# The first five rows of the second table fetched from place 17 on, into three further buffers

### Which function is being tuned?

```python
def peer_ffn(h, w_q, keys1, keys2, u_tab, v_tab):
    q = (hf @ w_q).reshape(tokens, PEER_HEADS, 2, PEER_HALF)
    s1 = jnp.einsum('thd,hnd->thn', q[:, :, 0], keys1)
    s2 = jnp.einsum('thd,hnd->thn', q[:, :, 1], keys2)
    ...  # top 16 of each half, then the top 16 of their 256 sums
    expert_id = jnp.take_along_axis(cand_id, pos, axis=-1)
    gate = jax.nn.softmax(top_score, axis=-1)
    def block(args):                    # 128 tokens, 128 experts each
        xb, idb, gb = args
        u_sel = u_tab[idb]
        act = jax.nn.gelu(jnp.einsum('tkd,td->tk', u_sel, xb), approximate=False)
        return jnp.einsum('tk,tkd->td', gb * act, v_tab[idb])

def hybrid_layer(x, ...):
    proj = rms_norm(x, norm1_g) @ w_in
    ...  # sb_o: stick-breaking attention; gdn_o: gated delta rule
    x = x + jnp.concatenate([sb_o, gdn_o], axis=-1) @ w_out
    return x + peer_ffn(rms_norm(x, norm2_g), peer_w_q, peer_keys1, peer_keys2, peer_u, peer_v)
```

### Which lines change?

The first five second-table rows are fetched at places 17 to 21, into the two last buffers of the ten and into three further ones that lie at 170, 174 and 84.5 KB; the three are used once. The next eight rows are fetched at places 29 to 36, and from the fourteenth on each at its place plus 36 as before, in ten buffers. The third of the further buffers is also the second of two cleared areas for weights, so that its clearing moves from place 16 to place 52, behind a wait for the use of the row; VectorE's wait for the clearing is counted for each area, and ScalarE waits for the use of the other two before it stages a projection there.

```diff
+V_ROWS = 10
+V_FIRST = [8, 9, 10, 11, 12]
+V_FIRST_AT, V_EARLY, V_EARLY_AT = 17, 8, 29
+def v_slots():
+    turns, out, last = {}, {}, {}
+    for n in range(PAIRS):
+        unused = [a for a in range(V_ROWS - 2) if a not in last]
+        if n < len(V_FIRST):
+            slot = V_FIRST[n]
+        else:
+            slot = unused[0] if unused else min(range(V_ROWS), key=lambda a: last[a])
+        turns[slot] = turns.get(slot, 0) + 1
+        out[n] = slot, turns[slot], last.get(slot, 0)
+        last[slot] = CONSUMED["v", n]
+    return out, last
+def v_steps():
+    at = {}
+    for n in range(PAIRS):
+        if n < len(V_FIRST):
+            step = V_FIRST_AT + n
+        elif n < len(V_FIRST) + V_EARLY:
+            step = V_EARLY_AT + n - len(V_FIRST)
+        else:
+            step = n + LAG
+        at.setdefault(step, []).append(n)
+    return at
...
-        v_row = [at(16 + 4 * i if i < 8 else 203 + 4 * (i - 8), D) for i in range(VB)]
+        v_row = [at(k, D) for k in [16 + 4 * i for i in range(8)] + [203, 207, 170, 174, 84.5]]
...
                 if free > 0:
                     pool.wait_ge(s["v_free"], free)
+                elif n == 2:
+                    pool.wait_ge(s["xss_rdy"], 2)
+                elif n == 4:
+                    pool.wait_ge(s["u_free"], 5)
+                elif n == len(V_FIRST):
+                    pool.wait_ge(*filled("q", 1, 1))
...
                 if n == UK // 2:
-                    pool.memset(zrows[0], 0.0)
+                    pool.memset(zrows[0], 0.0).then_inc(s["z_clear"], 1)
+                if n == UK + UK // 2 + 4:
+                    pool.wait_ge(s["v_free"], V_LAST[12])
                     pool.memset(zrows[1], 0.0).then_inc(s["z_clear"], 1)
-                if n == EARLY_AT:
-                    pool.wait_ge(*filled("q", 1, 1))
-                if EARLY_AT <= n < EARLY_AT + EARLY:
-                    gather_v(*divmod(n - EARLY_AT, UK))
-                if LAG + EARLY <= n < LAG + PAIRS:
-                    gather_v(*divmod(n - LAG, UK))
+                for m in V_AT.get(n, []):
+                    gather_v(*divmod(m, UK))
...
+                if g and u == 2:
+                    act.wait_ge(s["v_free"], max(V_LAST[10], V_LAST[11]))
...
-                        dve.wait_ge(s["z_clear"], 1)
+                        dve.wait_ge(s["z_clear"], k + 1)
```

More of the change, by code:

```diff
@@ L124 @@
 CONSUMED = consumed()
+V_ROWS = 10
[13 more added lines that the diff above has]
+    return out, last
+V_PLACES, V_LAST = v_slots()
+def v_steps():
[9 more added lines that the diff above has]
+    return at
+V_AT = v_steps()
 PAIR_KB = [130 + 8 * a for a in range(9)] + [48 + 8 * a for a in range(4)] + [16 + 8 * a for a in range(4)] + [203]
@@ L133, in pair_slots @@
     for a in range(5):
-        free[13 + a] = max(CONSUMED["v", n] for n in range(PAIRS) if n % 10 in (2 * a, 2 * a + 1))
+        free[13 + a] = max(V_LAST[2 * a], V_LAST[2 * a + 1])
     out, turns = {}, [0] * len(PAIR_KB)
@@ L447, in layer_kernel @@
         keysT = at(130, NS, NKEYS)
-        UB, VB = 8, 10
-        v_row = [at(16 + 4 * i if i < 8 else 203 + 4 * (i - 8), D) for i in range(VB)]
+        UB = 8
+        v_row = [at(k, D) for k in [16 + 4 * i for i in range(8)] + [203, 207, 170, 174, 84.5]]
         u_row = [at(48 + 4 * i, D) for i in range(UB)]
@@ L455, in layer_kernel @@
         first_row = [at(k, D) for k in (122, 126, 174, 80, 84, 170, 178, 182)]
-        EARLY, EARLY_AT = 8, 29
         zrows = [at(80, UK * ZG), at(84.5, UK * ZG)]
@@ L505, in layer_kernel @@
         u_in = [sem(f"u_in{i}") for i in range(UB)]
-        v_in = [sem(f"v_in{i}") for i in range(VB)]
+        v_in = [sem(f"v_in{i}") for i in range(len(v_row))]
         first_in = [sem(f"first_in{i}") for i in range(FIRST)]
@@ L566, in v_place @@
         def v_place(n):
-            return v_row[n % VB], v_in[n % VB], n // VB + 1, CONSUMED["v", n - VB] if n >= VB else 0
+            slot, turn_, free = V_PLACES[n]
+            return v_row[slot], v_in[slot], turn_, free
         def unit_rows(j):
```

### What did one profiled run look like?

The page is one execution under the profiler, slowest core; times in us unless marked ns, Lnnn a source line. Parts: engine busy times, 40 slices in busy tenths (PEclk is TensorE's granted clock), DMA queues, the critical chain, the costliest instruction groups (busy, mean ns, idle before and its releaser), DMA issues.

```text
span 1735.3 us, 16040 instructions
## 1 busy us (share of the span) xinstructions
PE 1358.9 (78%) x5094; PEld 698.9 (40%) x5094; DVE 1056.1 (61%) x2863; ACT 349.4 (20%) x776; POOL 779.0 (45%) x848
## 2 busy tenths in 40 slices
PE   8999989686767986885777868558787877788777
PEld 7766564332444653663222323012232333333233
DVE  5633368766753887776655765544564676666653
ACT  3322321211332222001101111011122222222221
POOL 3000025565665556665656666655443333334331
PEclk9999989898887888677879989689999998989999
DMA  4223638899997999998999998999999999999995
GB/s 172 74 98 122 254 100 273 337 412 386 392 369 287 338 393 391 359 327 341 411 403 410 393 363 336 376 418 417 419 421 422 421 421 422 421 421 422 421 422 232
DMA packets 130309, 599.37 MB, mean 345 GB/s; under 512 B 15920, under 2 KB 15920, under 8 KB 97456
## 3 DMA queue, kind: packets, MB, share of 16 engines
q0 software_dynamic: 115776, 536.92, 78.1%
q1 hardware_dynamic: 14256, 61.15, 9.3%
q10 hardware_dynamic: 192, 0.26, 0.0%
HBM read 596.18 MB, written 2.10 MB: 345 GB/s over the span
## 4 chain that ended last, share of the span: by engine, by line
PE 37%; DMA 29%; DVE 10%; another core or an unknown queue 9%; issue 8%; ACT 4%; POOL 2%; DVEq 1%; ACTq 0%; SPq 0%; POOLq 0%
DMA arena<-in_peer_uv,arena 20%; PE psum L1141 7%; DMA arena<-in_peer_v,arena 7%; PE psum L808 5%; PE psum L1122 5%; DVE arena L1878 4%; PE psum L1075 3%; PE psum L819 2%; PE psum L1056 2%; PE psum L940 1%; DVE arena L1523 1%; PE psum L933 1%; DMA arena<-in_peer_u,arena 1%; PE psum L859 1%
## 5 line engine op out<-in xcount | busy, mean ns | idle before, releaser
L1878 DVE CUSTOM_DVE_ANT_0 arena<-arena,psum 128x1024 f32<-128x1024 f32 x512 | 622.0, 1217 | 381.2 <-DMA arena<-in_peer_uv,arena 228.8
L1141 PE MATMUL psum<-arena 128*128 128x512 f32 x896 | 429.9, 637 | 100.0 <-ACT arena L1416 100.0
L732 POOL DMA_INDIRECT arena<-in_peer_u,arena x288 | 273.8, 951 | 361.6 <-PE psum L885 221.3
L744 POOL DMA_INDIRECT arena<-in_peer_v,arena x288 | 273.5, 950 | 222.4 <-PE psum L1122 101.3
L764 POOL DMA_INDIRECT arena<-in_peer_uv,arena x220 | 207.2, 942 | 324.5 <-PE psum L1141 282.7
L1141 PEld LDWEIGHTS psum<-arena 128*128 128x128 f32 x896 | 177.8, 203 | 355.2 <-issue 218.8
L1122 PE MATMUL psum<-arena 128*32 128x512 f32 x1152 | 231.4, 712 | 86.6 <-DMA arena<-in_peer_v,arena 57.6
L1122 PEld LDWEIGHTS psum<-arena 128*32 128x32 f32 x1152 | 41.3, 121 | 235.7 <-issue 130.0
L1416 ACT ACTIVATE arena<-arena 128x128 f32<-128x128 f32 x224 | 71.5, 390 | 304.3 <-DVE arena L1864 304.3
L808 PE MATMUL psum<-arena 128*128 128x512 f32 x256 | 123.8, 631 | 11.4 <-ACT arena L1291 4.2
L1075 PE MATMUL psum<-arena 128*128 128x512 f32 x224 | 102.7, 613 | 0.5 <-ACT arena L1344 0.5
(11 more groups left out here) (266 smaller groups left out, 1441.3 us busy)
## 6 DMA issues: line engine op xcount, KB each, us to landing
arena<-in_w_in SPq DMA_DIRECT2D x28, 1024.0 KB, 4.8
arena<-in_w_out SPq DMA_DIRECT2D x16, 512.0 KB
arena<-in_peer_w_q SPq DMA_DIRECT2D x16, 512.0 KB
arena<-in_peer_w_q SPq DMA_DIRECT2D x8, 1024.0 KB
arena<-in_peer_u,arena POOLq DMA_INDIRECT x292, 6.3
arena<-in_peer_v,arena POOLq DMA_INDIRECT x292, 21.5
arena<-in_peer_uv,arena POOLq DMA_INDIRECT x220, 27.5
arena<-in_x SPq DMA_DIRECT2D x4, 512.0 KB, 5.0
```

The lines of the kernel that those rows point to most:

```text
L732: pool.indirect_dma_start(row, None, u_d, bass.IndirectOffsetOnAxis(ap=eid[i % 2][:, c:c + 1], axis=0)).then_inc(landed, 16)
L744: pool.indirect_dma_start(row, None, v_d, bass.IndirectOffsetOnAxis(ap=eidT[k % (2 * PH // UH)][:, at_:at_ + 1], axis=0)).then_inc(landed, 16)
L1141: mm = pe.matmul(bank[y_bank[i][half]], diag_w[q % 2][:, j], row[:, D + half * 512:D + (half + 1) * 512], start=False, stop=c == SEL - 1, ...
L1878: dve.tensor_tensor_reduce(row, row, h2p[i], 1.0, 0.0, ALU.mult, ALU.add, dots[:, c:c + 1]).then_inc(s["u_free"], 1)
```

### What were the times without the change?

| | |
|---|---|
| median of 3 runs | 1738.68 us (1729.88 to 1743.5) |
| profiled execution, its own time | 1737.02 us |
| its span | 1735.3 us |
| busy: PE, DVE, POOL, ACT | 1358.9, 1056.1, 779.0, 349.4 us |
| moved by the DMA engines | 599.37 MB, mean 345 GB/s |
| chain that ended last, by engine | PE 37%, DMA 29%, DVE 10%, another core or an unknown queue 9%, issue 8% |

### What did the forecast say?

Limits in turn: VectorE's first-table dot products from about 272 to 298 us, full DMA engines from 336 us. Of at most 6 us gained, 3 to 4 came off 1738.7, giving 1735 us, 8 times in 10 between 1723 and 1745.

### What happened to the run time?

Change in run time: +1.3%.

The changed kernel took 1753.29 us, the median of 10 runs (1738.41 to 1759.95). The kernel before, run beside it, took 1737.12 us (10 runs, 1716.37 to 1755.29). The ratio is 1.0128, with a 95% interval of 1.0079 to 1.0177: slower by 1.3%. Ratios here leave out the runs that lie more than 1.5% above the fastest of the same kernel, so they can differ from what the medians say, either way. By medians the change is 16.2 us (0.9%) slower, by plain means of all runs 14.4 us. The profiled execution of the change, 1765.37 us, lies above all its timed runs, so the losses read from it are larger than the typical ones.

What follows compares the result with a forecast made beforehand.

Steps and rivals of the forecast that it cites:

- the sum: From 336 us five fewer issues, 6.2 us, and no 3.83 us wait; at most 6 us gained, 3 to 4 expected.
- no work added, and the fetches fit: From 272 to 298 us, 6.0 us of free transfer time is what the five moved rows need; the work stays equal.
- GpSimd had nearly caught up, as forecast: At places 17 to 28 GpSimd falls behind by at most about 3.5 us, and has caught up by place 29.
- that GpSimd saves 6.2 us of issues and a wait of 3.83 us from 336 us on: At 336 us, with DMA full, GpSimd saves both, so weights land sooner; at most 6 us gained.
- only a small reduction of the gain: TensorE's order sets when rows become free, so of at most 6 us gained only 3 to 4 were counted.
- that the moved clear and its wait cost nothing: The second clear, moved behind a wait for five consumed rows, costs nothing, since the ring waited for the same count.
- The rival forecast: Late first-table rows stop VectorE by 3 to 4 us, earlier queued transfers lengthen a later wait; end near 1744 us.

Runs made afterwards that it cites:

- the early fetches alone: The change with rows 5 to 7 back at places 34 to 36 and 8 to 12 at 44 to 48, its buffers kept: 1754.13 us against 1735.28 before, ratio 1.0136.

### Why was the prediction wrong?

**The outcome.** Forecast were 1735 us and a 0.90 chance of a change within 1%; the kernel took 1753.29 us against 1737.12, 16.2 us more by medians, ratio 1.0128. The cause isn't the early fetch. It is the new buffer arrangement of the first lap: thirteen buffers instead of ten, the waits that go with them, and the clear that had to move. With this arrangement alone, and every row fetched at its old place, the kernel took 1750.59 us against 1735.28, ratio 1.0130: the whole loss. The step of the prediction that failed is the price of this arrangement: the sum took one wait and five issues of GpSimd fewer as a gain of at most 6 us and the moved clear as nothing, and the arrangement alone measured 15.3 us slower by medians. Which part of it costs the time, the runs don't show. With the waits of ten buffers put back the kernel took 1747.82 us against 1733.72: by medians 14.1 us of the loss are left, by plain means 9.2 of 15.0, by the ratio of 1.0027 (0.9982 to 1.0072) none. With the clear put back and one buffer fewer it took 1739.53 us: 5.8 us by medians, 8.4 by means, ratio again 1.0027 (0.9982 to 1.0071).

**How it costs, as far as the traces show it.** GpSimd issues gathers 1.24 us apart and pauses about 2 us for a used buffer at every fourth second-table fetch, each 11.7 us. While it issues back to back, TensorE's signals reach the other engines late, counted from the end that the profile models for the products. From 430 to 630 us of the change, signals of products that ended in the first 4 us of such a run of gathers were 0.3 us late on average, those further into it 5.3, those outside one 0.3 (kernel before: 2.0, 4.8 and 0.9). At one step of the change TensorE's products ended at 486.86 us by the profile and ScalarE started on them at 502.71, 3.0 us after GpSimd's last issue; just after a pause the same step followed within 0.1 us. Where TensorE is ahead, the buffer is free when GpSimd comes, the pause fails, and the next one is long: two failed in the change between 449 and 514 us, stops of 11.51 and 14.14 us followed, and meanwhile VectorE's dot products fell from 3.6 to 21.3 us behind those of the kernel before. From 400 to 520 us the transfers dropped from 380 to 327 GB/s, and TensorE's granted clock from 0.84 to 0.74.

The pattern holds in all seven traces of kernels without built-in pauses, for the second-table rows 42 to 74 (about 440 to 570 us): wherever a pause failed or was shorter than 1.4 us, the one four rows later was 6.1 to 14.1 us (twelve times), and no other pause was longer than 2.3 us. The change has three such stops, the kernel before one, and the kernel with the clear put back none (spans 1763.6, 1735.3 and 1733.7 us). It is not a law: at row 34, between 415 and 429 us, the pause failed in all seven, and the next was 2.8 to 3.2 us.

**Right: no work added, and the fetches fit.** The bytes are the same. From 272 to 298 us the DMA share rose from 0.77 to 0.86, and VectorE was busy for 25.18 us after 25.08: the free transfer time took the rows without stopping VectorE. GpSimd had nearly caught up, as forecast, by the first-table fetch of place 29 (298.29 us, before 297.43). Of the gaps ahead of its issues that were to make this possible, given as 0.5 to 1.2 us at places 17 to 28, the one at place 17 was 2.71.

**Wrong: that GpSimd saves 6.2 us of issues and a wait of 3.83 us from 336 us on.** This took a wait as pure loss. The wait went, and two others of 6.73 and 5.95 us came at 353.72 and 364.34, since TensorE, for which they wait, was now 8.8 us late. The DMA share from 336 to 400 us fell from 1.01 to 0.91. TensorE's stop of 3.72 us for input weights was gone, which made good a part of its lateness, and nothing beyond that was gained.

**Left out: that GpSimd's issues reach TensorE by another way than the rows.** The prediction read that TensorE doesn't wait for second-table rows in this stretch, and took from its order only a small reduction of the gain. TensorE indeed didn't wait for rows. It waited for ScalarE, and ScalarE for TensorE's signals: 10.77, 6.50 and 8.58 us at 302 to 331 us, where the kernel before has one wait with a late signal, 8.42 us. This link, from the density of GpSimd's issues to TensorE's signals, had no term in the sum. The loss that it made here was recovered by 388 us (8.8 us late fell to 0.8); the one at 450 to 512 us was not.

**Not borne out: that the moved clear and its wait cost nothing.** The clear itself takes 1.07 us. But it is part of the arrangement that costs 1.3%, and with it back at place 16 and one buffer fewer no long stop was seen in the profile. That the clear alone costs the time isn't shown.

**The other side.** The rival forecast, an end near 1744 us by VectorE stopping for late first-table rows, had the direction, but neither the size nor the mechanism. The range, up to 1745 us, counted only local shifts of 3 to 6 us. It left out that a small change in when buffers come free can make a later pause fail, with a stop of up to 14 us behind it.

**What stays open.** With pauses of 2.5 us built into both kernels from place 74 to 106 neither had a long stop there, and the medians were 8.5 us apart in place of 16.2 (ratios to the kernel before 1.0089 and 1.0031, overlapping intervals). That fits about half of the loss coming from missed pauses; it isn't clear of the noise, and the rest isn't pinned down. Nor does the time follow the number of stops strictly: in the profiled executions the early fetches alone had two and a span of 1755.2 us, the kernel with the waits put back three and 1744.3. The mean lateness of the signals doesn't tell the kernels apart either: from 430 to 630 us it is 3.09 us before and 2.81 in the change. Signals over 8 us late number 4 before and 9 in the change, but 3 with the arrangement alone and none with the clear put back. How much of the loss is TensorE's lower clock behind the stops, with which it was busy 16.4 us longer, was not measured.

Why dense gathers go with late signals is not known. The load of the transfers alone doesn't do it: from 1300 to 1700 us they run at 421 GB/s in both kernels, more than the 355 and 319 GB/s from 430 to 630 us, and there the signals were 0.01 us late on average, with a gather issued each 2.5 us. The Trainium skill, "Perfetto Trace Analysis", section "Per-engine timelines", says that TensorE's shown end is an estimate, and that the semaphore update comes only when PSUM has acknowledged. That agrees in kind: the signals here come up to 15.8 us after the shown end, and within 0.1 us up to 238 us, before any gather; the page gives no such length. The Trainium skill, "SBUF — State Buffer", at its head, says that engine ports and DMA ports can't contend with each other; no run here tells whether the delay is a contention at all.

### What carries over to other kernels?

Before counting a wait as time to be won, look at what goes on during it: here GpSimd's 2 us waits were when other engines' signals came through, and where one was missing in the change the next took 11 to 14 us. More buffers can make an issuing engine run longer without a break, which isn't always a gain. When a change has several parts, undo the one that it is named after first: with the early fetch undone the ratio was still 1.0130.

### What was not expected of the hardware?

TensorE's signals were on average 0.01 us behind the modelled ends from 0 to 238 us, where no gathers are issued, and 2.8 to 3.1 us behind from 430 to 630 us, where GpSimd issues a gather each 1.24 us; single ones came 15.8 us behind. From 1300 to 1700 us, with the transfers at 421 GB/s and a gather each 2.5 us, the mean was 0.01 us again. With GpSimd paused for 8 to 19 us every four places from 430 to 630 us it was 0.39 to 0.54 us. A drain on GpSimd waited for the gathers under way as well, so that a pause meant to be 2.4 us took 8 to 19 us. And a kernel with the same code has medians of 1733.72 to 1741.37 us and single runs from 1713 to 1764 us, so that changes of a third of a per cent couldn't be told from none with 12 runs.
